# First stage of a decoder step: modulation products set between the turns, and the 40 projected columns made the stationary operand

## The edit

The turns of the tokens, of the sample rows and of the state are no longer one stretch: blocks 0 to 3 of the modulation are set before, between and after them. The copies of the first two blocks stand ahead of the copies of turned tokens on ScalarE. The turned state goes to banks 0 and 1 of PSUM and gets a signal of its own. In the projection the 40 columns are stationary, and the 520 tokens move in two halves; the sums (40 rows by 520) are copied to SBUF by VectorE before the last `xl`, turned back by five products, and copied to `raw` by two instructions in place of five.

```diff
--- before.py
+++ after.py
@@ -387,10 +387,10 @@
             ph.sem(n) for n in ("ada_turned", "ada_done", "cleared", "squared", "meaned", "rooted", "inverted"))
         scaled_act, scaled_dve, copied, kept_act, kept_dve = (
             ph.sem(n) for n in ("scaled_act", "scaled_dve", "copied", "kept_act", "kept_dve"))
-        shifts, scales, h_act, h_dve, tails, high, projected = (
-            ph.sem(n) for n in ("shifts", "scales", "h_act", "h_dve", "tails", "high", "projected"))
+        shifts, scales, h_act, h_dve, tails, high, projected, summed, state_turned, raw_turned = (
+            ph.sem(n) for n in ("shifts", "scales", "h_act", "h_dve", "tails", "high", "projected", "summed", "state_turned", "raw_turned"))
         ada_ps = ps[:, 5, 256:256 + 2 * KD * NMOD].rearrange("p (m n) -> p m n", n=NMOD)
-        tok_bank = [0, 1, 2, 3, 6]
+        sums = spare[0:40, 0:T]
         block = ph.block()
 
         def rows_bank(i):
@@ -436,12 +436,17 @@
             a.wait_ge(inverted, 1 + START)
             for i in (1, 3):
                 a.activation(x_rows[:, i, :], x_rows[:, i, :], ACT.Copy, scale=ss[:, i:i + 1]).then_inc(scaled_act, 1)
+
+            def keep_modulation(n):
+                a.wait_ge(ada_done, n + 1 + START)
+                a.activation(rows[:, n, :], ps[0:NMOD, 6 + n % 2, 0:256], ACT.Copy).then_inc(ada_kept, 1)
+
             for i in (1, 3):
+                keep_modulation(i // 2)
                 a.wait_ge(turned, 3 + i + START)
                 a.activation(hT[:, :, i * P:(i + 1) * P], rows_bank(i), ACT.Copy).then_inc(kept_act, 1)
-            for n in range(SLOTS):
-                a.wait_ge(ada_done, n + 1 + START)
-                a.activation(rows[:, n, :], ps[0:NMOD, 6 + n % 2, 0:256], ACT.Copy).then_inc(ada_kept, 1)
+            for n in range(2, SLOTS):
+                keep_modulation(n)
             a.wait_ge(scales, 2 + START)
             a.wait_ge(shifts, 1 + START)
             a.wait_ge(kept_dve, 3 + START)
@@ -466,23 +471,6 @@
             pe.wait_ge(rows_in, 64 + START)
             pe.transpose(ps[:, 5, 0:81], par_rows[:], consts[0:81, K_ID:K_ID + 81])
             pe.transpose(ps[:, 5, 128:224], tap_rows[:], consts[0:96, K_ID:K_ID + 96]).then_inc(turned, 1)
-            for i in range(NCH):
-                pe.wait_ge((scaled_dve, scaled_act)[i % 2], i // 2 + 1 + START)
-                if i >= 2:
-                    pe.wait_ge((kept_dve, kept_act)[i % 2], 1 + START)
-                for k in range(KD):
-                    last = pe.transpose(rows_bank(i)[:, k, :], x_rows[:, i, k * P:(k + 1) * P], ident)
-                last.then_inc(turned, 1)
-            pe.wait_ge(scaled_dve, 3 + START)
-            for k in range(KD):
-                last = pe.transpose(ps[:, 4, 128 + k * NB:128 + (k + 1) * NB], s_rows[:, k * P:(k + 1) * P],
-                                    consts[0:NB, K_ID:K_ID + NB])
-            last.then_inc(turned, 1)
-            pe.wait_ge(conv_in, 16 + START)
-            for c in range(CONV_T):
-                last = pe.transpose(ps[:, 6 + c // 12, c % 12 * 24:c % 12 * 24 + 24], st_rows[:, c * P:(c + 1) * P],
-                                    consts[0:24, K_ID:K_ID + 24])
-            last.then_inc(turned, 1)
 
             def turn_ada(n):
                 pe.wait_ge(ada_kept, n + 1 + START)
@@ -491,8 +479,7 @@
                                      start=True, stop=True)
                 last.then_inc(ada_turned, 1)
 
-            pe.wait_ge(copied, 4 + START)
-            for n in range(SLOTS):
+            def modulation(n):
                 pe.wait_ge(ada_in[n % ADA_SLOTS], 16 * (n // ADA_SLOTS) + 16 + START)
                 if n >= 2:
                     pe.wait_ge(ada_kept, n - 1 + START)
@@ -502,17 +489,48 @@
                 last.then_inc(ada_done, 1)
                 if n:
                     turn_ada(n - 1)
+
+            pe.wait_ge(copied, 2 + START)
+            modulation(0)
+            for i in range(NCH):
+                if i == 2:
+                    modulation(1)
+                pe.wait_ge((scaled_dve, scaled_act)[i % 2], i // 2 + 1 + START)
+                if i >= 2:
+                    pe.wait_ge((kept_dve, kept_act)[i % 2], 1 + START)
+                for k in range(KD):
+                    last = pe.transpose(rows_bank(i)[:, k, :], x_rows[:, i, k * P:(k + 1) * P], ident)
+                last.then_inc(turned, 1)
+            modulation(2)
+            pe.wait_ge(scaled_dve, 3 + START)
+            for k in range(KD):
+                last = pe.transpose(ps[:, 4, 128 + k * NB:128 + (k + 1) * NB], s_rows[:, k * P:(k + 1) * P],
+                                    consts[0:NB, K_ID:K_ID + NB])
+            last.then_inc(turned, 1)
+            modulation(3)
+            pe.wait_ge(conv_in, 16 + START)
+            pe.wait_ge(kept_dve, 2 + START)
+            for c in range(CONV_T):
+                last = pe.transpose(ps[:, c // 12, c % 12 * 24:c % 12 * 24 + 24], st_rows[:, c * P:(c + 1) * P],
+                                    consts[0:24, K_ID:K_ID + 24])
+            last.then_inc(state_turned, 1)
+            for n in range(4, SLOTS):
+                modulation(n)
             turn_ada(SLOTS - 1)
             pe.wait_ge(w_in, 32 + START)
-            pe.wait_ge(ada_kept, SLOTS + START)
             pe.wait_ge(kept_act, 2 + START)
             pe.wait_ge(tails, 2 + START)
             for k in range(KD):
                 pe.wait_ge((h_dve, h_act)[k % 2], k // 2 + 1 + START)
-                for i, n in enumerate(sizes):
-                    last = pe.matmul(ps[0:n, tok_bank[i], 0:40], hT[:, k, i * P:i * P + n], w[:, k, :],
+                for c in range(2):
+                    last = pe.matmul(ps[0:40, 2 + c, 0:HALF], w[:, k, :], hT[:, k, c * HALF:(c + 1) * HALF],
                                      start=(k == 0), stop=(k == KD - 1))
             last.then_inc(projected, 1)
+            pe.wait_ge(summed, 1 + START)
+            pe.wait_ge(copied, 4 + START)
+            for i, n in enumerate(sizes):
+                last = pe.transpose(ps[0:n, 0, i * 40:(i + 1) * 40], sums[:, i * P:i * P + n], consts[0:40, K_ID:K_ID + 40])
+            last.then_inc(raw_turned, 1)
 
         @block.vector
         def _(v):
@@ -536,9 +554,9 @@
                 v.tensor_copy(hT[:, :, i * P:(i + 1) * P], rows_bank(i)).then_inc(kept_dve, 1)
             v.wait_ge(turned, 7 + START)
             v.tensor_copy(tail[:], ps[:, 4, 128:128 + KD * NB].rearrange("p (k n) -> p k n", n=NB)).then_inc(kept_dve, 1)
-            v.wait_ge(turned, 8 + START)
+            v.wait_ge(state_turned, 1 + START)
             for g in range(2):
-                v.tensor_copy(st["stT"][:, g * 12:(g + 1) * 12], ps[:, 6 + g, 0:288].rearrange(
+                v.tensor_copy(st["stT"][:, g * 12:(g + 1) * 12], ps[:, g, 0:288].rearrange(
                     "p (c n) -> p c n", n=24)).then_inc(copied, 1)
             v.wait_ge(ada_turned, SLOTS + START)
             v.tensor_tensor(mod[:, 0:KD, :], ada_ps[:, 0:KD, :], over(par[:, 0:KD], NMOD), ALU.add).then_inc(shifts, 1)
@@ -559,10 +577,13 @@
             for k in range(KD):
                 v.wait_ge(high, k + 1 + START)
                 v.tensor_tensor(xl[:, k], hT[:, k], xh[:, k].bitcast(F32), ALU.subtract)
-            v.wait_ge(projected, 1 + START)
+                if k == 6:
+                    v.wait_ge(projected, 1 + START)
+                    v.tensor_copy(split_halves(sums), ps[0:40, 2:4, 0:HALF]).then_inc(summed, 1)
             v.wait_ge(cleared, 2 + START)
-            for i, n in enumerate(sizes):
-                v.tensor_copy(raw[0:n, i, :], ps[0:n, tok_bank[i], 0:40])
+            v.wait_ge(raw_turned, 1 + START)
+            v.tensor_copy(raw[:, 0:NCH, :], ps[:, 0, 0:NCH * 40].rearrange("p (i n) -> p i n", n=40))
+            v.tensor_copy(raw[0:NB, NCH, :], ps[0:NB, 0, NCH * 40:(NCH + 1) * 40])
 
 
 def heads_columns(io):
```

## The program it belongs to

```python
mod = silu(c) @ w_ada + b_ada                  # c: (1 + 8, D); shift1, scale1, ... each D wide
sh1, sc1 = ...                                 # the first 2 * D columns are made in this stage
h = rms(x) * g0 * (1.0 + sc1) + sh1
qkv_pre, z, b, a, q_nsa, kv_nsa, g_nsa, g_merge = split(h @ w_in)
# this stage makes b, a (8 columns each) and g_nsa (24): 40 columns in all
xp = concat([conv_buf, qkv_pre])               # conv_buf: the state of the short convolution, 8 * 3 rows
```

## Baseline

| | before |
|---|---|
| median of three runs | 1875.0 us |
| the profiled execution, its time | 1869.58 us |
| its span | 1868.1 us |
| TensorE busy with products | 1654.8 us (89%) |
| VectorE busy | 745.2 us (40%) |
| ScalarE busy | 551.0 us (29%) |
| granted TensorE clock, mean | 0.931 |

### Profiler output for the unedited kernel

The page is one execution under the profiler, slowest core; times in us unless marked ns, Lnnn a source line. Parts: engine busy times, 40 slices in busy tenths (PEclk is TensorE's granted clock), DMA queues, the critical chain, the costliest instruction groups (busy, mean ns, idle before and its releaser), DMA issues. The chain is left out here.

```text
span 1868.1 us, 30126 instructions
## 1 busy us (share of the span) xinstructions
PE 1654.8 (89%) x11733; PEld 1458.7 (78%) x11733; DVE 745.2 (40%) x1290; ACT 551.0 (29%) x890; POOL 163.0 (9%) x177
## 2 busy tenths in 40 slices
PE   4899999999999899968689899889894999997996
PEld 2599899989988798857564454459893999997996
DVE  1245554655555213323333344343527233332223
ACT  3243343333333222100023233241224333331222
POOL 0012312321232202100000000000000000000000
PEclk9899999999999968978869899989997999998997
DMA  6332213203222153456423343353212333332211
GB/s 191 113 80 76 71 34 90 67 23 90 67 84 63 34 153 91 142 179 183 140 85 104 117 146 107 119 178 117 68 45 91 90 90 90 90 90 93 93 62 46
DMA packets 228784, 181.72 MB, mean 97 GB/s; under 512 B 8662, under 2 KB 221135, under 8 KB 228521
## 3 DMA queue, kind: packets, MB, share of 16 engines
q1 hardware_dynamic: 203530, 161.83, 28.8%
q10 hardware_dynamic: 25184, 18.96, 3.3%
HBM read 166.31 MB, written 23.02 MB: 101 GB/s over the span
## 5 line engine op out<-in xcount | busy, mean ns | idle before, releaser
L704 PE MATMUL dn_pg<-proj_xh,dn_wh 128*128 128x260 f32 x832 | 179.6, 291 | 6.1 <-DVE dn_wl L1003 5.7
L704 PE MATMUL dn_pg<-proj_xl,dn_wh 128*128 128x260 f32 x832 | 179.1, 291 | 0.0
L704 PE MATMUL dn_pg<-proj_xh,dn_wl 128*128 128x260 f32 x832 | 175.6, 288 | 0.0
L251 PE MATMUL gu_ps<-fh_xh,gu_wh 128*128 128x260 f32 x704 | 142.3, 283 | 19.1 <-DVE gu_wl L310 19.1
L251 PE MATMUL gu_ps<-fh_xh,gu_wl 128*128 128x260 f32 x704 | 142.4, 284 | 0.0
L251 PE MATMUL gu_ps<-fh_xl,gu_wh 128*128 128x260 f32 x704 | 142.1, 284 | 0.0
L704 PEld LDWEIGHTS dn_pg<-proj_xh,dn_wh 128*128 128x128 f32 x832 | 131.0, 190 | 7.5 <-DVE dn_wl L1003 6.8
L704 PEld LDWEIGHTS dn_pg<-proj_xl,dn_wh 128*128 128x128 f32 x832 | 130.9, 190 | 0.0
L704 PEld LDWEIGHTS dn_pg<-proj_xh,dn_wl 128*128 128x128 f32 x832 | 130.5, 190 | 0.0
L251 PEld LDWEIGHTS gu_ps<-fh_xh,gu_wh 128*128 128x128 f32 x704 | 109.2, 190 | 19.5 <-issue 19.5
L251 PEld LDWEIGHTS gu_ps<-fh_xh,gu_wl 128*128 128x128 f32 x704 | 109.0, 189 | 0.0
(11 more groups left out here) (472 smaller groups left out, 3347.2 us busy)
## 6 DMA issues: line engine op xcount, KB each, us to landing
all_ring<-in_w_gu SPq DMA_DIRECT2D x44, 512.0 KB, 5.0
all_ring<-in_w_in SPq DMA_DIRECT2D x32, 512.0 KB, 6.9
att_ada<-in_w_ada SPq DMA_DIRECT2D x16, 1024.0 KB, 5.3
fd_ring<-in_w_down SPq DMA_DIRECT2D x8, 1408.0 KB, 6.4
all_ring<-in_w_in SPq DMA_DIRECT2D x10, 1024.0 KB, 5.9
fr_ada<-in_w_ada SPq DMA_DIRECT2D x8, 1024.0 KB, 8.7
dn_xs<-in_w_in SPq DMA_DIRECT2D x16, 512.0 KB, 3.8
all_ring<-in_cmp_w ACTq DMA_DIRECT2D x16, 512.0 KB, 4.4
```

The costliest lines, as they stand in the source:

```text
L251: last = pe.matmul(self.ps[:, j, c, 0:HALF], w[:, j, k, :], x[:, k0 + k, c * HALF:(c + 1) * HALF], start=(k0 + k == 0 and w is self.wh and ...
L704: last = pe.matmul(pg[:, j, c, 0:HALF], w[:, j, k, :], x[:, k, c * HALF:(c + 1) * HALF], start=(k == 0 and term == 0), stop=(k == KD - 1 a ...
```

## Timing with the edit

The edit hardly moved the run time (-0.27%).

The changed kernel takes 1865.78 us (median of 19 runs, 1861.83 to 1872.9) against 1870.87 us of the kernel before (19 runs, 1865.7 to 1879.56): a ratio of 0.9973, 95% interval 0.9961 to 0.9986. It is 5.1 us faster, or 0.27%, within the 0.5% named as the likeliest case. The median before stood at 1875.0 us after its first three runs and at 1870.87 us after 19, so the time saved is read from the ratio.

The account below looks back on a forecast made before the run. The prediction took the stage as a serial head paced by TensorE, so savings there reach the end. A net 4.3 us from the projection and 1.5 us from the order made some 6 us (0.3%): 1869 us, between 1861 and 1877.

Parts of the forecast that it names:

- likeliest case: Whole kernel: time within 0.5% of the kernel before, given a chance of 0.72.
- Step 1: Projection on TensorE: 32 instructions in place of 80, products ending near 81.4 us in place of 88.4, 7 us sooner.
- if the clock holds: Condition on the new projection's products ending near 81.4 us: TensorE's granted clock does not fall.
- forecast 8.2: New projection at full clock: its 32 instructions take about 8.2 us, as forecast for the kernel with the gap filled.
- pace by the last tile: End of the projection: the last tile of features, not ready until about 80.2 us, paces the products.
- Step 2: After the projection: copying sums adds about 0.7 us, ten turns 1.7, signals some 0.5; fewer copies return 0.2.
- forecast net gain: Projection stage: 7 us of earlier products against the added copy, turns and signals, leaving 4.3 us.
- Step 3: Modulation blocks set between the turns: worth 1.5 us, with block 0 landing by 28 us.
- reasons named: For the order: fills waits around 28 to 37 us, and may avoid the modulation's slow beginning, 8.76 us against 7.24.
- feared case: New projection at half clock, 14.7 us, added chain pure cost, late block 0 delaying token turns 3 us: about 1881 us.

## Review

### Why the prediction was right, and where its steps failed

**The main cause.** The kernel is 5.1 us faster (ratio 0.9973, 0.9961 to 0.9986) because the projection of the 40 columns takes less time when the columns are stationary and the tokens move. In three pairs of kernels that differ in this form alone, the stretch from the first use of the modulation to the copy into `raw` shortens by the same amount: from 17.0 to 11.6 us with the old order of the turns, from 18.6 to 13.3 us with the new one, and from 16.7 to 11.3 us where extra products with unused results filled TensorE's wait ahead of the projection. That is 5.3 to 5.5 us each time, in one trace of each kernel. With the new form alone the first product of the next stage came 4.1 us earlier in the trace (87.67 against 91.77 us); with the new order alone it came at 92.15 us. The run times of the halves cannot show this split: 2.3 us for the form (ratio 0.9987, 0.9972 to 1.0003) and 1.5 us for the order (0.9989, 0.9976 to 1.0002) are both within their noise. In the three pairs the run times point the same way as the traces, but the form is worth less in them, 0.13%, 0.18% and 0.19%, or 2.3 to 3.6 us; whether the whole 5.4 us reaches the end stays open.

**How the form gains.** The old form is 80 instructions that each load up to 128 stationary columns to move 40; the new one is 32 that load 40 and move 260. Weight loads took 13.44 us in the old projection and 4.63 us in the new one. The Trainium skill, page "TensorE: Matmul & The Clock Gate", section "LDWEIGHTS (loading the stationary operand)", says that a load's time goes by the columns of the stationary operand; the traces agree in direction, not in proportion: at a granted clock of 1.00 a load of 40 columns took 117 ns at the median and one of 128 columns 192 ns, at 0.50 they took 191 and 333 ns. The clock adds to it, and more, by the estimate below. In four kernels with the old form it fell to half ahead of or during the narrow products and stayed there to their end, even with no gap ahead of them. In the new form it returned to 1.00 during the products, or never fell. The share of each can be estimated from the traces. At 1.00 the first ten narrow instructions took 1.07 us (in the old form with an unused product behind each tile), so that 80 would take 8.6 us; at 0.50 throughout, with the new order alone, they took 16.8. In the new form 14 instructions took 6.0 us at 0.50 and 18 took 4.1 us at 1.00, so that 32 would take 13.8 and 7.3 us. At one and the same clock the form would save 1.3 to 3.0 us of products, of which the turn back of the sums takes 1.1. By this estimate most of the 5.4 us is the clock that the new form keeps or wins back. It is not shown by a run: the old form never ran through at 1.00.

**Step 1, the products end 7 us sooner: too large.** The prediction set the condition "if the clock holds". It did not: the clock fell in the 1.8 us in which TensorE waited for the first tile, and the first 6 us of the new projection, 72.7 to 78.7 us, ran at half. The products took 10.15 us in place of the forecast 8.2, and ended 5.6 us sooner (82.82 against 88.41 us), of which 0.5 us is the earlier end of the modulation: 5.1 us in place of 7. With the gap filled by products they took 8.1 us, the forecast length, and the kernel 1863.01 us. So the pace by the last tile was the right bound at full clock; that the clock survives the gap, as it had in the trace before, was the wrong assumption. Nothing in the trace before could tell: with the new form alone the instructions up to the gap are the same, and the clock fell in it.

**Step 2, the added chain costs 2.9 us less 0.2: too large.** The copy of the sums took 0.69 us, as forecast. The turns took 0.47 us and not 1.7: they are five instructions, not ten, because a turn is recorded as one instruction and not as two like a product; the 32 token turns of the four groups already showed that (8 tiles times 4 groups). Each took 0.09 us, not the 0.17 read off the token turns. From the last product to the start of the copies into `raw` are 1.4 us, of which the shorter copies return 0.2. They also hide behind the last `xl`, which VectorE does while TensorE turns. This error and that of the products nearly cancel, which is luck: the forecast net gain was 4.3 us, and from the end of the modulation to the first DeltaNet product the stage gained 4.0 us (20.36 against 16.40).

**Step 3, the order is worth 1.5 us: near in size, from both of the reasons named.** Block 0 was assumed to land by 28 us and came later: it began at 30.33 us, after 3.39 us of waiting (at 29.2 to 29.4 us in the three other kernels with the new order), and pushed the token turns back to 35.83 us. From VectorE's reciprocal of the norms to the first use of the modulation the kernel before took 44.0 us and the changed kernel 41.8. TensorE's waits in this stretch shrank by 0.8 us (2.1 to 1.3) and its busy time by 1.4 (41.9 to 40.5). The second part is the slow beginning, which is shorter but not gone. In the old order the turns of the first two groups of tokens took 0.42 us each and later ones 0.27 (medians), and the modulation then began at half clock (0.81 between 37 and 46 us). In the new order block 0 alone is slow, 5.57 us where each later block took 3.62. The clock column says 1.00 there, but its products took 0.61 us each at the median and later ones 0.38, much as at a granted 0.50 and 1.00 (0.63 and 0.38), so the column alone does not tell the pace of this early stretch. Three kernels with the old order took 44.0, 45.7 and 44.9 us for the stretch, four with the new one 41.8, 42.4, 42.2 and 42.4 us. That saving reaches the end only if the projection does not lose it again; with the old projection it did, in the trace: DeltaNet began at 92.15 us against 91.77.

**The total.** About 6 us was forecast (0.3%) and 5.1 us measured. The range held, with the caveat that the products' gain and the cost of the added chain were both put too high, and that these errors met in it. The time itself rests on the 19 runs of each kernel: the two profiled executions differ by 0.9 us only (spans of 1868.1 and 1867.2 us). The feared case, half clock through the whole new projection with the turns as pure cost, did not happen: the last 18 instruction records or so ran at full clock (79 to 83 us).

### What to carry to other kernels

When one side of a small projection is much narrower than 128, it is worth trying to make the narrow side stationary and let the long side move, with the turn back counted at its real cost: here 1.4 us of chain against 5 us of products. Price the new instructions at both clock levels and look at what TensorE does just before them; here a wait of 1.8 us cost 2.0 us more in the products behind it. A reordering that fills waits is worth what the following stage does not lose again, so read the gain at the next stage's first instruction.

### What was not expected of the hardware

Useless work made the kernel faster: eight instructions in a gap of 1.8 us kept the granted clock at 1.00 and brought `raw` from 84.19 to 81.23 us (0.9 us of it by an earlier end of the modulation), and the kernel took 1863.01 us, a ratio of 0.9959 to the kernel before where the change alone has 0.9973 (the intervals overlap). Without them the same gap cost the clock in some traces only: in two kernels it stayed at 1.00 through the gap (the kernel before, and the one with a wide product after every ten narrow ones), in three it fell (the changed one and each half of the change alone). And the clock fell to 0.50 during the 40-column products without any wait ahead of them: with the old projection and the gap filled, TensorE had been busy for 3.86 of the 4 us from 70 to 74 us, and the level changed between 74 and 75 us. A wide product after every ten narrow ones, in the kernel before, did not keep the clock at 1.00 either.
